# Summing the squares of two RMS norms by matmuls inside the projections instead of by vector adds

**Profiler page.** The page is one execution under the profiler, slowest core; times in us unless marked ns, Lnnn a source line. Parts: engine busy times, 40 slices in busy tenths (PEclk is TensorE's granted clock), DMA queues, the critical chain, the costliest instruction groups (busy, mean ns, idle before and its releaser), DMA issues.

```text
span 2339.6 us, 48669 instructions
## 1 busy us (share of the span) xinstructions
PE 2269.1 (97%) x18378; PEld 2182.1 (93%) x18378; DVE 1648.1 (70%) x2555; ACT 985.2 (42%) x1370; POOL 8.4 (0%) x18
## 2 busy tenths in 40 slices
PE   4899999999999999989999999999999999999999
PEld 3678888999999999989999999999999999999999
DVE  3465565899986666888887888875556766676764
ACT  3322222455444343445444444444445444444442
POOL 0000000000000000000000000000000000000000
PEclk7999999999999999999999999999999999999999
DMA  9956455433446667994555554555556444444443
GB/s 383 419 210 236 187 205 214 173 126 143 143 177 254 238 251 267 338 362 162 182 186 188 188 189 179 179 195 188 188 184 213 156 164 147 154 150 159 146 176 130
DMA packets 69511, 475.62 MB, mean 203 GB/s; under 512 B 7728, under 2 KB 9776, under 8 KB 18384
## 3 DMA queue, kind: packets, MB, share of 16 engines
q1 hardware_dynamic: 68688, 467.59, 54.6%
q0 software_dynamic: 768, 7.26, 0.8%
HBM read 469.58 MB, written 5.24 MB: 203 GB/s over the span
## 4 chain that ended last, share of the span: by engine, by line
PE 82%; DVE 9%; issue 2%; ACT 1%; DVEq 1%; ACTq 0%
PE acc L764 78%; PE aux L764 3%; DVE lo L1125 3%; DVE ar L1342 1%; DVE qla L1335 1%; DVE sc L1314 1%; DVE tt L1340 0%; DVE qlb L1335 0%; DVE raw L1135 0%; PE aux L1020 0%; DVE yab L1141 0%; ACT hi L460 0%; DVE yab L1142 0%; DVE hxu L1142 0%; ACT n L635 0%
## 5 line engine op out<-in xcount | busy, mean ns | idle before, releaser
L1125 DVE TENSOR_TENSOR lo<-raw,hi 128x1024 fp32r<-128x1024 f32 (+1 forms) x716 | 812.3, 1168 | 194.7 <-ACT hi L460 190.9
L460 ACT ACTIVATE hi<-raw 128x1024 fp32r<-128x1024 f32 (+1 forms) x716 | 695.7, 1012 | 313.8 <-PE acc L764 256.4
L764 PE MATMUL acc<-hx,hi 128*128 128x256 f32 (+1 forms) x3072 | 661.0, 312 | 4.3 <-DVE lo L1125 3.8
L764 PEld LDWEIGHTS acc<-hx,hi 128*128 128x128 f32 x3072 | 495.0, 188 | 40.8 <-issue 6.9
L764 PE MATMUL acc<-hxu,hi 128*128 128x256 f32 x2816 | 502.7, 282 | 7.5 <-DVE hxu L1142 7.4
L764 PE MATMUL acc<-hx,lo 128*128 128x256 f32 (+1 forms) x1536 | 473.4, 308 | 0.0
L764 PEld LDWEIGHTS acc<-hxu,hi 128*128 128x128 f32 x2816 | 432.4, 189 | 8.8 <-issue 7.5
L764 PE MATMUL acc<-hxu,lo 128*128 128x256 f32 x1408 | 394.6, 280 | 0.0
L764 PE MATMUL acc<-u,hi 128*128 128x272 f32 (+1 forms) x2048 | 382.3, 287 | 0.0
L764 PEld LDWEIGHTS acc<-u,hi 128*128 128x128 f32 x2048 | 317.3, 188 | 4.5 <-issue 2.5
L764 PEld LDWEIGHTS acc<-hx,lo 128*128 128x128 f32 x1536 | 288.8, 188 | 17.5
(11 more groups left out here) (293 smaller groups left out, 2292.9 us busy)
## 6 DMA issues: line engine op xcount, KB each, us to landing
raw<-wts SPq DMA_DIRECT2D x390, 1024.0 KB, 4.9
raw<-wdown SPq DMA_DIRECT2D x64, 704.0 KB, 4.1
xc<-xct SPq DMA_DIRECT2D x1, 4096.0 KB, 12.6
rawx<-wts SPq DMA_DIRECT2D x2, 1024.0 KB, 28.9
x<-xct SPq DMA_DIRECT2D x1, 2048.0 KB, 10.0
park<-x POOLq DMA_DIRECT2D x1, 2048.0 KB, 10.8
xf<-park POOLq DMA_DIRECT2D x1, 2048.0 KB, 9.3
outt<-outs SPq DMA_DIRECT2D x16, 128.0 KB, 3.7
```

The lines of the kernel that those rows point to most:

```text
L460: A.activation(HI[:, slot, a:b, 0:P], RAW[:, p % 4, a:b, :], ACT.Copy).then_inc(hi_half, 1)
L764: return pe.matmul(*a, **k)
L1125: V.tensor_tensor(LO[:, slot, a:b, 0:P], RAW[:, p % 4, a:b, :], HI[:, slot, a:b, 0:P].bitcast(F32), ALU.subtract).then_inc(lo_half, 1)
```

**Timings so far.**

| | before |
|---|---|
| time, median of 3 runs | 2343.28 us (2341.36 to 2343.68) |
| profiled execution | 2341.36 us, span 2339.6 us |
| TensorE matmuls busy | 2269.1 us (97%), 18378 records |
| VectorE busy | 1648.1 us (70%) |
| ScalarE busy | 985.2 us (42%) |
| chain that ended last, by engine | PE 82%, DVE 9%, issue 2%, ACT 1% |
| L1448, adds into S2 | 16 of 128x256, median 419 ns |
| L1549, adds into S3 | 16 of 128x512, median 684 ns |
| matmuls of S2, S3 and squares with ONESR | 6 and 6 records, 379 ns median |

**Reference program.**

```python
x = x + g1 * out_x                       # out_x = merged @ w_o
x = x + g2 * conv_ffn(modulate(rms_norm(x, norm2_g[l]), sh2, sc2),
                      w_up[l], ffn_dw[l], ffn_db[l], w_down[l], True)
return rms_norm(x, final_g)              # and a second rms_norm at the head of the second block

def rms_norm(x, g):
    x32 = x.astype(jnp.float32)
    y = x32 * lax.rsqrt(jnp.mean(x32 * x32, axis=-1, keepdims=True) + EPS)
    return (y * g.astype(jnp.float32)).astype(x.dtype)
```

**Patch.** VectorE no longer adds squares. TensorE accumulates them in AUX: a matmul of ONESR with a tile of zeros (the former S2, now ZERO) opens the accumulation, one in the first turn of the merge stage and two ahead of "down"; between the halves of each product of "out", and of the second product of each column of "down", TensorE multiplies ONESR with the squares of the column before (one matmul in "out", two in "down"), and the last square closes the sum as before. For the first column the buffer read holds zeros. ScalarE and VectorE reuse a buffer of squares once TensorE has read it. The matmuls of S2 and S3 are gone.

```diff
-        S2 = at("s2", cbase + 4.625, [P, T])
+        ZERO = at("zero", cbase + 4.625, [P, T])
-        S3 = at("s3", 195.5, [P, 2, T])
...
-                    act.wait_ge(s2_added, 1 + 4 * i + jj)
+                    act.wait_ge(ss2_mm, 1 + 4 * i + jj)
...
-            act.wait_ge(ss2_mm, 1 + 1)
+            act.wait_ge(ss2_mm, 1 + KD + 1)
...
-                    act.wait_ge(s3_added, 1 + 2 * i + jj)
+                    act.wait_ge(ss3_mm, 1 + 2 * i + jj)
...
-                act.wait_ge(ss3_mm, 1 + 1)
+                act.wait_ge(ss3_mm, 1 + KD + 1)
...
             merge_columns(0, True)
+            pe.wait_ge(zero_set, 1)
+            mm(AUX[:, 0, 0:T], ONESR[:], ZERO[:], start=True, stop=False)
             with pe.Fori(1, ITERS["merge"]) as i:
                 merge_columns(i)
 
             with pe.Fori(0, ITERS["out"]) as i:
+                def squares(n):
+
+                    pe.wait_ge(sq2_done, 1 + 4 * i + n + 1)
+                    mm(AUX[:, 0, 0:T], ONESR[:], SQ2[:, n % 2, :], start=False, stop=False).then_inc(ss2_mm, 1)
+
                 for jj in range(4):
                     prod("out", i, 2 * jj, lambda k: MRG[:, 0, k, 0:T], lambda k: MRG[:, 1, k, 0:T], lambda k: ACC[:, jj, 0:T],
-                         inputs=mrg_ready if jj == 0 else None, each=4)
-            pe.wait_ge(s2_added, 1 + KD)
-            mm(AUX[:, 0, 0:T], ONESR[:], S2[:], start=True, stop=False)
+                         between=lambda: squares(jj - 1), inputs=mrg_ready if jj == 0 else None, each=4)
             pe.wait_ge(sq2_done, 1 + KD)
             mm(AUX[:, 0, 0:T], ONESR[:], SQ2[:, 1, :], start=False, stop=True).then_inc(ss2_mm, 1)
...
+            pe.wait_ge(bank_free, PROD0["down"] - 3)
+            for n in range(2):
+                mm(AUX[:, n, 0:T], ONESR[:], ZERO[:], start=True, stop=False)
             with pe.Fori(0, ITERS["down"]) as i:
+                def squares(n):
+
+                    pe.wait_ge(zero_set, 2)
+                    pe.wait_ge(sq3_done, 1 + 2 * i + n + 1)
+                    pe.wait_ge(sq3f_done, 1 + 2 * i + n + 1)
+                    for m in range(2):
+                        ins = mm(AUX[:, m, 0:T], ONESR[:], SQ3[:, n % 2, m, :], start=False, stop=False)
+                    ins.then_inc(ss3_mm, 1)
+
...
                         prod("down", i, p, lambda k: SH[:, DT * q + k, 0:T], lambda k: SL[:, DT * q + k, 0:T],
                              lambda k: ACC[:, jj, 0:T], lambda k: (q == 0 and k == 0, q == 3 and k == DT - 1),
-                             bank_wait=u - 4 if q == 0 else False)
+                             bank_wait=u - 4 if q == 0 else False,
+                             between=(lambda: squares(jj - 1)) if q == 1 else None)
             def last_squares():
 
+                pe.wait_ge(sq3_done, 1 + KD)
+                pe.wait_ge(sq3f_done, 1 + KD)
                 pe.wait_ge(sqm_sum, 1)
                 mm(AUX[:, 2, 0:NMETA], ONESR[:], SQMS[:], start=True, stop=True)
-                pe.wait_ge(s3_added, 1 + KD)
-                for m in range(2):
-                    mm(AUX[:, m, 0:T], ONESR[:], S3[:, m, :], start=True, stop=False)
-                pe.wait_ge(sq3_done, 1 + KD)
-                pe.wait_ge(sq3f_done, 1 + KD)
                 for m in range(2):
                     ins = mm(AUX[:, m, 0:T], ONESR[:], SQ3[:, 1, m, :], start=False, stop=True)
                 ins.then_inc(ss3_mm, 1)
...
-                        V.memset(S2[:], 0.0).then_inc(zero_set, 1)
+                        V.memset(ZERO[:], 0.0).then_inc(zero_set, 1)
...
-                    dve.wait_ge(sq2_done, 1 + j)
-                    dve.wait_ge(s2_added, 1 + j)
-                    V.tensor_tensor(S2[:], S2[:], SQ2[:, 1 - jj % 2, :], ALU.add).then_inc(s2_added, 1)
...
-            V.memset(SQ3[:, 1], 0.0)
-            V.memset(S3[:], 0.0).then_inc(zero_set, 1)
+            V.memset(SQ3[:, 1], 0.0).then_inc(zero_set, 1)
...
-                        if q == 0:
-                            dve.wait_ge(zero_set, 2)
-                            dve.wait_ge(sq3_done, 1 + j)
-                            dve.wait_ge(sq3f_done, 1 + j)
-                            dve.wait_ge(s3_added, 1 + j)
-                            V.tensor_tensor(S3[:], S3[:], SQ3[:, 1 - jj], ALU.add).then_inc(s3_added, 1)
...
-                    dve.wait_ge(s3_added, 1 + 2 * i + jj)
+                    dve.wait_ge(ss3_mm, 1 + 2 * i + jj)
```

More of the change, by code:

```diff
@@ L290, in build @@
         a_copied, cv_ready, cv_sig, s_hidden = sem("a_copied"), sem("cv_ready"), sem("cv_sig"), sem("s_hidden")
-        s2_added, s3_added = sem("s2_added"), sem("s3_added")
         in_x1b, x2_chunk, sq3_done, ss3_mm, rs3_done = (
@@ L1110, in _ @@
             V = nc.vector
-            for one in (vt_ready, ya_ready, yb_ready, s_hidden, mix_ready, sq3f_done, s2_added, s3_added):
+            for one in (vt_ready, ya_ready, yb_ready, s_hidden, mix_ready, sq3f_done):
                 dve.sem_inc(one, 1)
@@ L1439, in _ @@
             dve.wait_ge(in_x1, 16)
-            dve.wait_ge(zero_set, 1)
             with dve.Fori(0, ITERS["out"]) as i:
```

**Forecast.** The prediction took TensorE to bound both stages: 49 x 0.46 = 22.5 us of added matmuls, under 1 us for 32 re-entries, about nothing back from what is removed. It gave 2366 us, between 2361 and 2370.

**Outcome.** The kernel now needs 0.78% more time.

| | before | after |
|---|---|---|
| time, median | 2342.60 us | 2361.28 us (2360.41 to 2363.82) |
| ratio, 95% interval | | 1.0078, 1.0065 to 1.0089 |
| profiled execution | 2341.36 us, span 2339.6 us | 2360.78 us, span 2359.0 us |
| TensorE matmuls busy | 2269.1 us, 18378 records | 2288.0 us, 18474 records |
| VectorE busy | 1648.1 us | 1632.9 us |

The kernel became 18.7 us slower; by its interval the loss is between 15 and 21 us. Larger sets give nearly the same: 2360.4 us over 29 executions of the kernel after and 2341.2 over 26 of the kernel before, 19.2 us apart. TensorE got 96 records more, which is 48 matmuls (51 new, 3 gone). VectorE lost 15 us of work, and the time shows next to nothing of it.

What follows compares the result with a forecast made beforehand.

Steps and rivals of the forecast that it cites:

- TensorE sets the pace, so added matmuls lengthen the stages: Output and down projections: TensorE is busy 22.00 of 22.00 and 80.00 of 80.00 us, so every added matmul lengthens the stage.
- The rival: VectorE and weight DMA (0.97 busy in the output stage) pace the stream, matmuls fill gaps; near 2345 us, same 0.04.
- The adds taken from VectorE give nothing back: Both stages: removing 16 adds of 0.42 us and 16 of 0.68 us, off the path, gives nothing back directly.
- The new waits for squares do not bind: Output stage: last square ready about 1.5 us after TensorE left the product; its matmul stands about 2.8 us behind.
- Removing the three sums of S2 and S3 gives nothing: Ends of output and down: summing matmuls ran in shadow; TensorE still waited 0.78 and 0.38 us, so removal gives about nothing.
- The price of one matmul, 0.43 to 0.49 us, taken as 0.46, and something for 32 re-entries: Added matmuls on TensorE: 49 x 0.46 = 22.5 us, plus something under 1 us for leaving and re-entering the stream.
- What the change would give back: Only the two matmuls at the start of down may fall into a weight wait; removed adds and sums give about nothing.

**Why the kernel became slower, and by less than forecast.**

**The main cause.** The sums of squares moved from VectorE, which had time to spare in both stages, to TensorE, which had none: 51 fp32 matmuls of 128x256 at 0.434 us each, 22 us, in a stream that sets the pace. With the same squares read as fp32r, and every wait and every matmul kept, the kernel took 2344.65 us in place of 2361.28. Adding 48 such matmuls that wait for nothing to the old kernel, its vector adds kept, made it 20.5 us slower than it was beside that run. Moving the output stage's part alone cost 6.0 us, for a third of the matmuls.

**TensorE sets the pace, so added matmuls lengthen the stages: right.** It was busy for 22.00 of 22.00 and 80.00 of 80.00 us in stretches of both stages, before and after, and in the same 80 us it completed 665 records instead of 682. The rival, that VectorE and the weight transfers pace the stream and the matmuls fill hidden gaps, would have left the time near 2345 us, and it fails by the 20.5 us of the matmuls that wait for nothing.

**The adds taken from VectorE give nothing back: right.** VectorE was busy for 15 us less, but inside the two stages TensorE had waited for it only in the first product of each, for weights. With the adds kept, the 16 pairs in the down stage cost 13.9 us, their own 0.87 each; without the adds they cost 0.865 each.

**The new waits for squares do not bind: right.** TensorE waited for a square only at the end of each stage, where it did before.

**Removing the three sums of S2 and S3 gives nothing: right.** They had run while TensorE waited for the last square; that wait grew from 0.8 to 1.4 us and from 0.4 to 1.3 us, and neither the norm behind the output stage nor the product behind the down stage began earlier: in the output stage 1.71 us lay between its last weight matmul and the matmul of the last square before, and 1.72 after; at the end of the down stage the weight matmuls stopped for 2.50 us before and 2.52 after, from start to start.

**The price of one matmul, 0.43 to 0.49 us, taken as 0.46, and something for 32 re-entries: too high.** The matmul measured 0.434 us at each of the 16 places in the output stage and 0.865 a pair in the down stage, and that holds entry and exit. The forecast had read 1.11 us for four records at the end of the down stage, with the last one's 0.38 taken off. There they stood behind a matmul of 16 columns and one of them lasted 0.46 us; between full-size matmuls the same four span 1.02 us, and 1.02 - 0.38 puts them 0.214 us apart instead of 0.243. For 49 matmuls this is 49 x 0.026 = 1.3 us too much, and what was added for the re-entries, up to 1 us, was not there to be paid: one matmul takes 0.434 us with one re-entry, and two take 0.865 with one. The Trainium skill, page "FP8 and Floating Point Precision", section "TensorE Precision Notes", says that true fp32 takes four passes through the array. The trace agrees roughly: in fp32r the same matmul held TensorE for about 0.12 us, and 0.434 is 3.7 times the 0.117 us of an fp32r matmul in this stream.

**What the change would give back was the step that failed.** The forecast let only the two openers ahead of the down stage fall into a wait, and put everything else that the change could give back at nothing. In the traces 3.0 us more came back, in three places:

- At the start of the down stage TensorE waits for the second half of the first weights. VectorE splits them after clearing two tiles, and the change clears one less, 0.49 us. So here work taken from VectorE did give something back. With the two openers of 0.87 us running meanwhile, the gap fell from 2.13 to 0.75 us. In the profile before, the waits of that stretch show this gap: 1.85 us for `lo`.
- In the old kernel's trace the clock was at 1.2 GHz for 3.4 us after that wait, in the new one's it was not. By stage lengths that is about 1.3 us of the 2.7 that the down stage gave back (13.9 put in, 11.2 grown, 1.4 of it the gap). Making the start of the down stage alone as in the change shortened that stage by 2.8 us in its trace at full clock. But the total moved by 0.7 us within an interval of -0.14% to +0.04%, and in another kernel the same wait of 1.85 us kept the full clock. So the shorter gap is a gain of the change by the traces, though no total confirms it by itself, and the clock is partly the luck of one trace. The Trainium skill, page "TensorE: Matmul & The Clock Gate", section "What's actually happening", says that the gate follows how busy the engine was recently and that the moment of a switch varies from run to run. The traces fit that without proving it: behind one and the same wait the mean clock of 8 us was 0.79 twice and 1.00 once.
- The output stage put in 6.9 us and grew by 5.7. One wait of 0.4 us for weights, 0.5 from start to start, vanished behind the first new matmul. The other 0.7 us lie in a stream whose old matmuls follow each other every 0.1173 us instead of every 0.1183. That came with the adds kept as well, so relief of VectorE is not its cause. With the output stage's part moved alone the same code took 0.4 us longer, so some of it may be spread; the cause stays open.

Together: 51 x 0.434 = 22.1, less 0.9 (openers hidden), 0.5 (clearing), 1.3 (clock) and 1.2 (output stage) is 18.2 us. With the 1.6 us of spread at the start of the program that makes 19.8 us in the profiled execution, where the span grew by 19.4. The medians differ by 18.7 us, and over the larger sets of executions by 19.2. Set against the forecast of 22.7 us (2366 less 2343.3), price and re-entries were 1.5 us too much and the three gains 3.0 us that it lacked. The low end of the range, 2361 us, rests on none of its terms: at its lowest price, 49 x 0.43 = 21.1 us, the sum comes to 2364.4. That the measured 2361.28 lies so near that end is luck, and 0.7 us of the distance to 2366 is the baseline, which was 2343.28 in three executions and 2342.60 in four.

**What to carry to other kernels.**

Before moving small work from a free engine to TensorE, look at the windows of the stage: where TensorE is full, each matmul is paid in full, however small the work is that it replaces, and fp32 costs nearly four times what fp32r costs at this size. Price an inserted instruction from start to start between neighbours like those that it will have, not at the end of a stage. When TensorE's stream gets longer, list the waits that it has in that stage: inserted work can hide in them, and the forecast will be too high there.

**What the runs showed of the hardware.**

- A 128x128 by 128x256 matmul in fp32 is two records and holds TensorE for 0.434 us in a stream of fp32r matmuls; in fp32r it is one record and 0.117 us. Each record has a weight load of its own, and no run here tells whether the load or the multiplication sets the time. One fp32 matmul between fp32r ones takes 0.434 us and two take 0.865, so a switch between the two kinds costs nothing that these starts show.
- After a wait of 1.85 us at the same place, with the same stream of matmuls ahead of it, the mean granted clock of the 8 us around it was 0.79 in two traces, which is 3.4 us at 1.2 GHz, and 1.00 in a third, 2.4 GHz throughout.
